# Dilated attention on one core: the output gate's product placed ahead of the head's long minimum on VectorE, and its high and low parts one step later

## The chip, the core and the metric

The kernel runs on one core of one Trainium2 chip. Its time is the device time of one execution in microseconds (us). Engines are called TensorE, VectorE, ScalarE and GpSimd; the rows of the profile call them PE (PEld for its weight loads), DVE, ACT and POOL, and SP the queue that issues most transfers.

## What is computed

Two transformer blocks over 512 tokens of width 1024, all in fp32. The change lies in the last attention of the second block, a causal dilated attention with 4 heads of width 128, where each head has three query sets against the same keys (windows of 128 tokens at a stride of 1, 512 at 4 and 2048 at 16), and a gated output:

```python
for g, (window, dilation) in enumerate(DILATED_GROUPS):       # (128, 1), (512, 4), (2048, 16)
    o_g, l_g = dilated_window_attention(q[:, :, g], k, v, window, dilation)
    outs.append(o_g)
    lses.append(l_g)
wts = jax.nn.softmax(jnp.stack(lses, axis=0), axis=0)
o = jnp.einsum('gbsh,gbshd->bshd', wts, jnp.stack(outs, axis=0))
y = o.reshape(Bsz, S, B_VW) * jax.nn.silu(z.astype(jnp.float32))
return y.astype(h.dtype) @ w_out
```

Weighting three softmaxes by their denominators is one softmax over the three sets of logits together. So the kernel takes, for a query, one minimum of the negated logits over all three sets, one exponential with one sum, adds the three parts key by key, and divides.

## The kernel before

**Matrix products.** Every large product is made of three: both factors are split into a high part (fp32r) and a low part (value minus high part), and TensorE adds high by high, high by low and low by high. Weights come in slabs of 128x2048 through one queue; ScalarE makes the high part of a slab, GpSimd the low part (a subtraction, whole or in quarters, L547 and L564).

**The stage of the change.** It handles 16 units, 4 heads h by 4 tiles t of 128 queries; unit 4h+t has (t+1)*128 keys. Each engine's program goes over steps 0 to 19, and its order is written out by hand. Unit u goes through this pipeline:

1. TensorE, step u: the three sets of logits (`d_logits`, L1341), into one of two groups of three PSUM banks. It waits until the minimum of unit u-2 is taken.
2. VectorE, step u: mask and minimum (`unit_least`, L2430, rows of L2448). From 384 elements for t=0 to 1280 for t=3, the head's long minimum. Its result `negmax` releases ScalarE.
3. ScalarE, step u: the exponential with its sum (L1916), in place in one of four buffers `prob3`.
4. GpSimd, step u: two additions that bring the three sets together (L704 and L706, semaphore `w_sum`). At steps 8, 9, 12 and 13 a quarter of a weight slab's low part stands ahead of them (L564).
5. VectorE, step u+2: reciprocal of the sum and normalising (`unit_probs`, L2455, rows of L2460 and L2462). At steps with `step % 4` 0 or 3 it stands ahead of that step's minimum, else behind.
6. TensorE, step u+3: transposes (L887), into bank 6; ScalarE copies them out (L1527).
7. TensorE, step u+4: the product with the values (rows of L715 with `prob3T,v`), into a quarter of bank 7. After t=3 bank 7 holds a whole head.

At steps 7, 11, 15 and 19, where TensorE has written t=3 of head h, VectorE makes the gated output: `prob_y`, the product of bank 7 and the gate `z3T` (L2476, semaphore `at_y`), then its high part (a cast, L2478) and its low part (a subtraction, L2479, semaphore `at_lo`). TensorE waits for `at_y` before it writes the next head into bank 7, and for `at_lo` before `head_products` (L1355), the product of a head with the output weights. These begin at step 16 on TensorE, between the last units' work, and go on behind step 19; then comes the rest of the program, among it the gate of the last addition.

On VectorE an instruction on whose result the next one depends is followed by a wait (`link`). All queues are in order.

Of the kernel before, what the change touches and what calls it, by code (L numbers as in the profile page):

```python
# [21 lines left out]
ALU = mybir.AluOpType  # L22
# [5 lines left out]
S = 512  # L28
# [131 lines left out]
LAG_T, LAG_OUT = 3, 4  # L160
# [35 lines left out]
def word_of(u):  # L196

    return 4 * (u % 4)
# [27 lines left out]
def _program(nc, A, ctx):  # L226
# [3 lines left out]
    def place(name, kib, words, dtype=F32, parts=P):  # L230
        return nc.alloc_sbuf_tensor_at(name, [parts, words], dtype, offset=SB0 + int(kib * 1024))

    def arena(name, kib, words, dtype=F32, parts=P):
        return place(name, ARENA + kib, words, dtype, parts)

    def sem(name):
        return ctx.enter_context(nc.semaphore(name))
# [104 lines left out]
    k3T, z3T = arena("k3T", 24, 4 * S), arena("z3T", 40, 4 * S)  # L342
# [9 lines left out]
    prob_y = place("prob_y", 84, S)  # L352
    y3_hi, y3_lo = place("y3_hi", 64, 4 * S, F32R), place("y3_lo", 72, 4 * S, F32R)

    banks = ctx.enter_context(nc.psum_tensor("banks", [P, 8, 512], F32))
# [23 lines left out]
    at_tr, at_trc, at_out, at_hi, at_lo = (sem(n) for n in ("probs_T", "probs_T_copied", "attn_out", "attn_hi", "attn_lo"))  # L379
    selected = sem("selected")  # L380
    sums_made, st_sl = sem("sums_constants"), sem("stick_sp_lo")
    at_y = sem("attn_bank_read")
# [1541 lines left out]
    def _(dve):  # L1924
        links = [0]

        def link(ins):

            links[0] += 1
            ins.then_inc(chain_v, 1)  # L1930
            dve.wait_ge(chain_v, links[0])
# [80 lines left out]
        U_C, U_A, U_D = 0, 16, 48  # L2012
# [45 lines left out]
        for step in range(16 + LAG_OUT):  # L2058
# [10 lines left out]
            if (step - LAG_OUT) % 4 == 3 and step >= LAG_OUT:  # L2069
                h = (step - LAG_OUT) // 4  # L2070
# [240 lines left out]
        for step in range(4 + 2):  # L2311
            if step < 4:
                h = step
# [5 lines left out]
            if step >= 2:  # L2319
                h = step - 2  # L2320
# [5 lines left out]
            if 1 <= step <= 4:  # L2326
                h = step - 1
# [6 lines left out]
                for t in range(NT):  # L2334
                    i4 = slice(4 * t + h, 4 * t + h + 1)
                    y = o2[:, t * D + h * 256:t * D + (h + 1) * 256]
                    dve.scalar_tensor_tensor(out=y, in0=banks[:, 4 + t, 0:256], scalar=den_inv[:, i4], in1=y, op0=ALU.mult,
                                             op1=ALU.mult).then_inc(m_h, 1)
            if step >= 2:
                h = step - 2  # L2340
# [89 lines left out]
        def unit_least(step):  # L2430
            u, t = U_D + step, step % 4
            n = (t + 1) * P
            n0 = min(n, 256)
            b = word_of(u)
            dve.wait_ge(at_log, u + 1)
            dve.wait_ge(at_tr, u - 3)
            buf, b0 = prob3[u % 4], 3 * (u % 2)
            if t == 3:
                parts = [(buf[:, 256:256 + 1280], flat[:, b0 * 512 + 256:b0 * 512 + 1536], dil[:])]
            elif t == 2:  # L2440
                parts = [(buf[:, S - 256:S], banks[:, b0, 0:256], dil[:, 0:256]),
                         (buf[:, S:S + 2 * n].rearrange("p (w c) -> p w c", w=2), banks[:, b0 + 1:b0 + 3, 0:n],
                          dil[:, 256:].rearrange("p (w c) -> p w c", w=2)[:, :, S - n:S])]
            else:
                parts = [(buf[:, S - n:S + 2 * n].rearrange("p (w c) -> p w c", w=3), banks[:, b0:b0 + 3, 0:n],
                          dil[:].rearrange("p (w c) -> p w c", w=5)[:, 0:5:2, 256 - n:256])]
            for i, (packed, logits, mask) in enumerate(parts):
                ins = dve.tensor_tensor_reduce(out=packed, in0=logits, in1=mask, scale=-scale_c,  # L2448
                                               scalar=3.0e38 if i == 0 else negmax[:, b:b + 1], op0=ALU.add, op1=ALU.min,
                                               accum_out=negmax[:, b + i:b + i + 1])  # L2450
                if i < len(parts) - 1:
                    link(ins)
            ins.then_inc(at_neg, 1)

        def unit_probs(step):  # L2455
            u, t = U_D + step - 2, (step - 2) % 4
            n = (t + 1) * P
            b, buf = word_of(u), prob3[u % 4]
            dve.wait_ge(at_exp, u + 1)
            link(dve.reciprocal(inverse[:, b:b + 1], total[:, b:b + 1]))  # L2460
            dve.wait_ge(w_sum, 2 * (step - 1))
            dve.tensor_scalar(buf[:, S:S + n], buf[:, S:S + n], inverse[:, b:b + 1], None, ALU.mult).then_inc(at_norm, 1)  # L2462

        for step in range(16 + LAG_OUT):
            probs_first = step % 4 in (0, 3)
            if probs_first and 2 <= step <= 17:
                unit_probs(step)
            if step < 16:
                unit_least(step)
            if not probs_first and 2 <= step <= 17:  # L2470
                unit_probs(step)
            if (step - LAG_OUT) % 4 == 3 and step >= LAG_OUT:
                h = (step - LAG_OUT) // 4
                y, hi, lo = prob_y[:], y3_hi[:, h * S:(h + 1) * S], y3_lo[:, h * S:(h + 1) * S]
                dve.wait_ge(at_out, U_D + 4 * h + 4)
                dve.tensor_tensor(y, banks[:, 7, :], z3T[:, h * S:(h + 1) * S], ALU.mult).then_inc(at_y, 1)  # L2476
                dve.wait_ge(at_y, h + 1)
                link(dve.tensor_copy(hi, y))  # L2478
                dve.tensor_tensor(lo, y, hi.bitcast(F32), ALU.subtract).then_inc(at_lo, 1)  # L2479
# [39 lines left out]
```

## Time and profile before

| | |
|---|---|
| median of 3 runs | 1568.92 us (1567.63 to 1568.95) |
| the profiled execution's own time | 1567.16 us |
| its span in the trace | 1565.4 us |
| TensorE busy | 1529.0 us, 98% of the span |
| VectorE, ScalarE, GpSimd busy | 700.2, 596.7, 693.3 us |
| the granted TensorE clock | 9 tenths or more in all 40 slices |
| the stage of the change | from about 1437 to 1490 us of the span |

The page sums up one execution. Beside it the trace gives instructions in order of time, groups by line, who waited for whom, and the chain of work that ended last. In the list of groups, long times such as GpSimd's 4.6 us for a whole slab's low part lie beside TensorE's work. Times in rows are counted from the start of the span.

### The profile page before, as it was taken

Reading aid. Unit: us, or ns where it says so; the run is one execution under the profiler, and the core shown is the slowest. Engines: PE = TensorE matmul, PEld = TensorE weight load, DVE = VectorE, ACT = ScalarE, POOL = GpSimd, SP = SyncE. Lnnn points to the kernel's source line nnn. Section 1 sums busy time; section 2 is a strip of 40 time slices with the busy share of each in tenths; the row PEclk is TensorE's granted clock in tenths of the full one; section 3 lists DMA queues with packets and bytes.
Section 4 is the critical chain, followed back from the end, with each engine's and each line's share of the span. In section 5 each row is a group of like instructions: output and inputs, shape, how many; then the busy total and the mean of one; then the engine's idle time right before and its main releaser. Section 6 shows DMA issues by size and latency. Waiting matters only on the chain.

```text
span 1565.4 us, 19693 instructions
## 1 busy us (share of the span) xinstructions
PE 1529.0 (98%) x7585; PEld 1252.2 (80%) x7585; DVE 700.2 (45%) x1147; ACT 596.7 (38%) x908; POOL 693.3 (44%) x312
## 2 busy tenths in 40 slices
PE   7999999999999999999999999999999999999898
PEld 6877966868888888888888887888878888887687
DVE  4157855382243326656655005630035346445733
ACT  5353245573223315221222114422344444455452
POOL 5423365233555545534444344444432434454632
PEclk9999999999999999999999999999999999999999
DMA  7323311102333332333332225443421232322021
GB/s 233 112 75 112 105 54 48 41 21 76 87 97 100 114 108 68 108 107 86 102 107 81 108 82 70 98 106 91 126 68 54 81 108 81 95 81 81 28 69 67
DMA packets 144966, 138.26 MB, mean 88 GB/s; under 512 B 7760, under 2 KB 118224, under 8 KB 144892
## 3 DMA queue, kind: packets, MB, share of 16 engines
q1 hardware_dynamic: 140676, 130.79, 29.0%
q10 hardware_dynamic: 4216, 6.45, 1.3%
q8 instruction: 51, 0.84, 0.2%
q14 instruction: 23, 0.19, 0.0%
HBM read 135.09 MB, written 2.13 MB: 88 GB/s over the span
## 4 chain that ended last, share of the span: by engine, by line
PE 89%; DVE 3%; ACT 3%; POOL 3%; issue 1%; DMA 1%; SPq 0%; DVEq 0%; ACTq 0%; POOLq 0%
PE banks L715 86%; POOL w_lo L564 2%; PE banks L741 2%; PE banks L887 1%; DMA raw<-in_w_mem_kv 1%; ACT w_hi L1427 0%; PE banks L1303 0%; DVE prob L2448 0%; POOL prob L704 0%; DVE resid L2212 0%; ACT k L1854 0%; ACT junk L1693 0%; POOL prob L706 0%; ACT junk L1686 0%; DVE head_ms L2410 0%
## 5 line engine op out<-in xcount | busy, mean ns | idle before, releaser
L547 POOL TENSOR_TENSOR w_lo<-raw,w_hi 128x2048 fp32r<-128x2048 f32 x104 | 481.3, 4628 | 602.3 <-ACT w_hi L1427 602.3
L715 PE MATMUL banks<-h_hi,w_hi 128*128 128x512 f32 (+1 forms) x904 | 348.0, 385 | 2.4 <-DVE h_lo L1991 0.9
L715 PE MATMUL banks<-h_hi,w_lo 128*128 128x512 f32 (+1 forms) x904 | 340.4, 377 | 0.0
L715 PE MATMUL banks<-h_lo,w_hi 128*128 128x512 f32 (+1 forms) x904 | 340.1, 376 | 0.0
L1427 ACT ACTIVATE w_hi<-raw 128x2048 fp32r<-128x2048 f32 x126 | 238.8, 1896 | 214.8 <-PE banks L715 209.4
L715 PEld LDWEIGHTS banks<-h_hi,w_hi 128*128 128x128 f32 x904 | 169.9, 188 | 42.5 <-issue 9.7
L715 PE MATMUL banks<-w_hi,h_hi 128*128 128x512 f32 (+1 forms) x544 | 199.3, 366 | 0.0
L715 PE MATMUL banks<-w_hi,h_lo 128*128 128x512 f32 (+1 forms) x544 | 198.1, 364 | 0.0
L715 PE MATMUL banks<-w_lo,h_hi 128*128 128x512 f32 (+1 forms) x544 | 198.1, 364 | 0.0
L715 PEld LDWEIGHTS banks<-h_hi,w_lo 128*128 128x128 f32 x904 | 169.7, 188 | 32.2
L715 PEld LDWEIGHTS banks<-h_lo,w_hi 128*128 128x128 f32 x904 | 170.0, 188 | 29.0
L564 POOL TENSOR_TENSOR w_lo<-raw,w_hi 128x512 fp32r<-128x512 f32 x84 | 113.2, 1367 | 96.1 <-ACT w_hi L1427 91.0
L715 PEld LDWEIGHTS banks<-w_hi,h_hi 128*128 128x128 f32 x544 | 102.7, 189 | 16.7 <-issue 0.9
L715 PEld LDWEIGHTS banks<-w_hi,h_lo 128*128 128x128 f32 x544 | 102.6, 189 | 16.4
L715 PEld LDWEIGHTS banks<-w_lo,h_hi 128*128 128x128 f32 x544 | 102.7, 189 | 15.8
L2253 DVE TENSOR_TENSOR f_lo<-ff_prod,f_hi 128x512 f32 x22 | 102.8, 4675 | 4.3 <-DVE f_hi L2251 2.9
L1717 ACT ACTIVATE ff_sig<-banks 128x512 f32<-128x512 f32 x22 | 13.2, 600 | 175.8 <-PE banks L715 175.8
L1972 DVE TENSOR_REDUCE meansq<-sumsq 128x1 f32<-128x2 f32 (+4 forms) x19 | 2.9, 153 | 151.1 <-ACT junk L1686 130.4
L715 PE MATMUL banks<-w_hi,f_lo 128*128 128x512 f32 x176 | 68.5, 389 | 0.0
L715 PE MATMUL banks<-w_hi,f_hi 128*128 128x512 f32 x176 | 68.5, 389 | 0.0
L715 PE MATMUL banks<-w_lo,f_hi 128*128 128x512 f32 x176 | 68.5, 389 | 0.0
L1666 ACT ACTIVATE gate<-banks,col 128x512 f32<-128x512 f32 x24 | 16.5, 689 | 130.5 <-PE banks L715 130.5
(310 smaller groups left out, 2330.9 us busy)
## 6 DMA issues: line engine op xcount, KB each, us to landing
raw<-in_w_in SPq DMA_DIRECT2D x56, 512.0 KB, 4.0
raw<-in_w_ffn_in SPq DMA_DIRECT2D x44, 512.0 KB, 4.8
raw<-in_w_in_a SPq DMA_DIRECT2D x32, 512.0 KB, 5.7
raw<-in_w_ffn_out SPq DMA_DIRECT2D x22, 512.0 KB, 4.0
raw<-in_w_ple_gate SPq DMA_DIRECT2D x16, 512.0 KB, 4.6
raw<-in_w_in_b SPq DMA_DIRECT2D x16, 512.0 KB, 4.3
raw<-in_w_mem_kv SPq DMA_DIRECT2D x8, 512.0 KB, 5.7
raw<-in_w_out SPq DMA_DIRECT2D x8, 512.0 KB, 3.6
```

What stands on the lines that cost most here:

```text
L547: pool.tensor_tensor(slot_of(w_lo, slot), slot_of(raw, slot), slot_of(w_hi, slot).bitcast(F32), ALU.subtract).then_inc(lo_made, 1)
L564: ins = pool.tensor_tensor(w_lo[:, c], raw[:, c], w_hi[:, c].bitcast(F32), ALU.subtract)
L715: return pe.matmul(out, lhsT, rhs, start=start, stop=stop, **kw)
L741: ins = pe.transpose(banks[:, transposed_bank(name, k), t * P:(t + 1) * P], rows(t)[:, k * P:(k + 1) * P], const("ident"))
L887: ins = pe.transpose(banks[:, 6, kt * P:(kt + 1) * P], src[:, kt * P:(kt + 1) * P], const("ident"))
L1427: act.activation(slot_of(w_hi, slot, words), slot_of(raw, slot, words), ACT.Copy).then_inc(hi_made, 1)
L1666: act.activation(gate[slot][:], banks[:, 2 * slot, :], ACT.Sigmoid, bias=col[:, ds(V_BGATE + KD * (s % 3) + ft, 1)]).then_inc(ev_a, 1)
L1717: act.activation(ff_sig[:], banks[:, 2 * slot, :], ACT.Sigmoid).then_inc(ev_a, 1)
L1972: link(dve.tensor_reduce(meansq[:, c], pieces, AX_X, ALU.add))
L2253: dve.tensor_tensor(lo, ff_prod[:], hi.bitcast(F32), ALU.subtract).then_inc(lo_ffn, 1)
```

## The change

The product moves from behind the long minimum of steps 7, 11 and 15 to ahead of it, and the cast and the subtraction move to the end of the next step: behind the minimum of step 8 and of step 12, and behind the normalising of step 16. The last head, at step 19, has no minimum and keeps its order. From the second head on, the product also waits for `at_lo` of the head before, since it overwrites `prob_y`.

```diff
--- before.py
+++ after.py
@@ -2465,15 +2465,19 @@
             probs_first = step % 4 in (0, 3)
             if probs_first and 2 <= step <= 17:
                 unit_probs(step)
+            if (step - LAG_OUT) % 4 == 3 and step >= LAG_OUT:
+                h = (step - LAG_OUT) // 4
+                dve.wait_ge(at_out, U_D + 4 * h + 4)
+                if h:
+                    dve.wait_ge(at_lo, 8 + h)
+                dve.tensor_tensor(prob_y[:], banks[:, 7, :], z3T[:, h * S:(h + 1) * S], ALU.mult).then_inc(at_y, 1)
             if step < 16:
                 unit_least(step)
             if not probs_first and 2 <= step <= 17:
                 unit_probs(step)
-            if (step - LAG_OUT) % 4 == 3 and step >= LAG_OUT:
-                h = (step - LAG_OUT) // 4
+            if step in (8, 12, 16, 16 + LAG_OUT - 1):
+                h = 3 if step > 16 else step // 4 - 2
                 y, hi, lo = prob_y[:], y3_hi[:, h * S:(h + 1) * S], y3_lo[:, h * S:(h + 1) * S]
-                dve.wait_ge(at_out, U_D + 4 * h + 4)
-                dve.tensor_tensor(y, banks[:, 7, :], z3T[:, h * S:(h + 1) * S], ALU.mult).then_inc(at_y, 1)
                 dve.wait_ge(at_y, h + 1)
                 link(dve.tensor_copy(hi, y))
                 dve.tensor_tensor(lo, y, hi.bitcast(F32), ALU.subtract).then_inc(at_lo, 1)
```

Only VectorE's order differs. On VectorE, steps 7 and 8 (and in the same way 11 and 12): L2448 is the minimum, `prob_182` to `prob_185` are the four buffers of units with t = 0 to 3, L2460 and L2462 the normalising.

```order
+L2473 TENSOR_TENSOR prob_y<-banks,z3T 128x512
 L2448 ISA prob_185,negmax<-banks,dil 128x1280
 L2448 ISA negmax 128x1
-L2476 TENSOR_TENSOR prob_y<-banks,z3T 128x512
-L2478 CAST y_hi<-prob_y 128x512
-L2479 TENSOR_TENSOR y_lo<-prob_y,y_hi 128x512
 L2460 RECIPROCAL inverse<-total 128x1
 L2462 TENSOR_SCALAR prob_184<-prob_184,inverse 128x384
 L2448 ISA prob_182,negmax<-banks,dil 128x384
 L2448 ISA negmax 128x1
+L2482 CAST y_hi<-prob_y 128x512
+L2483 TENSOR_TENSOR y_lo<-prob_y,y_hi 128x512
```

The product now precedes the long minimum; the normalising of t=2 and the first minimum of the next head follow the long minimum directly, and the cast and the subtraction stand behind them.

On VectorE, steps 15 to 17, behind the last long minimum, as the change has it:

```order
 L2460 RECIPROCAL inverse<-total 128x1
 L2462 TENSOR_SCALAR prob_184<-prob_184,inverse 128x384
+L2482 CAST y_hi<-prob_y 128x512
+L2483 TENSOR_TENSOR y_lo<-prob_y,y_hi 128x512
 L2460 RECIPROCAL inverse<-total 128x1
 L2462 TENSOR_SCALAR prob_185<-prob_185,inverse 128x512
```

The cast and the subtraction of the third head, which stood ahead of these rows, now stand between the last two normalisings.

## Rows read from the trace of the kernel before

**Rows 1.** The page: busy time by engine; the chain that ended last, by engine.
```profile
PE 1529.0 (98%) x7585; PEld 1252.2 (80%) x7585; DVE 700.2 (45%) x1147; ACT 596.7 (38%) x908; POOL 693.3 (44%) x312
...
PE 89%; DVE 3%; ACT 3%; POOL 3%; issue 1%; DMA 1%; SPq 0%; DVEq 0%; ACTq 0%; POOLq 0%
```

**Rows 2.** Chain that ended last, from 1451 to 1483 us: start us, us, what.
```profile
1452.60 1.49 DVE prob L2448
...
1455.67 1.36 POOL prob L704
...
1462.18 0.74 POOL prob L706
...
1463.07 0.89 issue
1463.96 1.48 DVE prob L2448
...
1475.31 1.48 DVE prob L2448
```

**Rows 3.** VectorE in order of time: start, duration, line, what [idle before <-releaser].
```profile
1445.69 0.42 DVE L2462 TENSOR_SCALAR prob<-prob,inverse 128x384 f32<-128x384 f32 x1 [0.94 <-POOL prob L706]
...
1454.02 0.69 DVE L2476 TENSOR_TENSOR prob_y<-banks,z3T 128x512 f32<-128x512 f32 x1
1454.74 0.43 DVE L2478 CAST y_hi<-prob_y 128x512 fp32r<-128x512 f32 x1
1455.20 0.69 DVE L2479 TENSOR_TENSOR y_lo<-prob_y,y_hi 128x512 fp32r<-128x512 f32 x1
1455.81 0.15 DVE L2460 RECIPROCAL inverse<-total 128x1 f32<-128x1 f32 x1
1456.00 1.23 DVE L2462 TENSOR_SCALAR prob<-prob,inverse 128x384 f32<-128x384 f32 x1
1457.15 0.55 DVE L2448 CUSTOM_DVE_ANT_1 prob<-banks,dil 128x384 f32<-128x384 f32 x1
...
1458.70 0.65 DVE L2462 TENSOR_SCALAR prob<-prob,inverse 128x512 f32<-128x512 f32 x1
...
1463.01 1.02 DVE L2462 TENSOR_SCALAR prob<-prob,inverse 128x256 f32<-128x256 f32 x1 [0.75 <-POOL prob L706]
...
1480.61 0.49 DVE L2462 TENSOR_SCALAR prob<-prob,inverse 128x512 f32<-128x512 f32 x1 [0.62 <-POOL prob L706]
```

**Rows 4.** TensorE in order of time, same columns.
```profile
1452.51 1.06 PE L715 MATMUL banks<-prob3T,v 128*128 128x128 f32 x8
...
1458.12 1.89 PE L715 MATMUL banks<-k3T,q3T 128*128 128x256 f32 x6
1459.85 0.60 PE L887 MATMUL banks<-sq,prob 128*128 128x128 f32 x4
...
1463.21 1.06 PE L715 MATMUL banks<-prob3T,v 128*128 128x128 f32 x8
...
1466.19 0.46 PE L715 MATMUL banks<-prob3T,v 128*128 128x128 f32 x2 [1.04 <-DVE prob_y L2476]
...
1468.63 0.55 PE L887 MATMUL banks<-sq,prob 128*128 128x128 f32 x3 [0.68 <-DVE prob L2462]
...
1481.51 0.60 PE L887 MATMUL banks<-sq,prob 128*128 128x128 f32 x4
```

**Rows 5.** GpSimd in order of time, same columns.
```profile
1446.25 1.28 POOL L704 TENSOR_TENSOR prob<-prob 128x512 f32<-128x512 f32 x1 [0.66 <-ACT prob L1916]
...
1467.01 1.34 POOL L704 TENSOR_TENSOR prob<-prob 128x512 f32<-128x512 f32 x1 [2.32 <-ACT prob L1916]
...
1495.27 4.62 POOL L547 TENSOR_TENSOR w_lo<-raw,w_hi 128x2048 fp32r<-128x2048 f32 x1 [14.76 <-ACT w_hi L1427]
```

**Rows 6.** Line 2253 of VectorE, another low part, in the feed-forward: duration ns min/median/max.
```profile
L2253 DVE TENSOR_TENSOR f_lo<-ff_prod,f_hi x22: 1224/4832/5021, 622.6 to 845.7; 128x512 f32 x22
```

**Rows 7.** Who waited for whom, 1451 to 1483 us: total us, times, longest.
```profile
PE banks L887 <- DVE prob L2462: 2.6, 3, 1.3
...
PE banks L715 <- DVE prob_y L2476: 1.6, 3, 1.0
```

## The prediction

> **What bounds the kernel now.** I read the page first. TensorE is busy for 98% of the span and makes 89% of the chain that ended last [rows 1]: over the whole program only what keeps TensorE waiting counts. The stage of the change is one of the few places where it does wait, so next come the waits between 1451 and 1483 us. There TensorE stands 2.6 us for a normalising on VectorE and 1.6 us for the gate's product, three times each [rows 7]. It looks as if an earlier product would pay. The chain of that stretch says otherwise. Followed back in time, it does not run through the product. It runs from the long minimum (1452.60) through ScalarE's exponential to GpSimd's window sums (1455.67), over GpSimd's sums and slab quarters without a gap to the sum that ends at 1462.92, over the normalising of the t=1 unit, and into the next long minimum (1463.96) [rows 2]. The next turn ends in the long minimum of 1475.31 [rows 2]. The two turns take 11.36 and 11.35 us. So the long minimum is a link of the binding chain, and what is set ahead of it on VectorE moves the whole turn; what stood behind it did not. That is the heart of the forecast. Times below are against this profiled execution, 1567.16 us, which stands 1.76 us under the median of the runs.
>
> **The first product.** Before, the long minimum of step 7 starts at 1452.60 [rows 2]. In the changed order VectorE must first wait for the values' product of t=3, eight matmuls from 1452.51 for 1.06 us, so to 1453.57 [rows 4]; with 0.04 us for the signal (an estimate) the gate's product starts at 1453.61. It holds the engine for 0.61 us: its duration of 0.69 us is that of the subtraction, behind which the next instruction starts 0.61 us later (1455.20 to 1455.81) [rows 3]. The minimum starts at 1454.22, **1.62 us late**. Nothing hides this, since the exponential, the sums and the next long minimum are all queued behind it.
>
> **The second and third product.** Here VectorE comes from the normalising of t=1, which starts at 1463.01 and takes 1.02 us [rows 3], while TensorE's values' product of the head ends at 1463.21 + 1.06 = 1464.27 [rows 4]. Taken so, the product would wait 0.3 us. I expect no wait, because TensorE gets there sooner: before, its transposes of 1459.85 stood behind logits that ran from 1458.12 [rows 4], though their normalising was over at 1459.35 [rows 3]. The logits come sooner once the normalising of t=2 does (next part), so this piece can start some 0.45 us sooner, which covers the 0.3. What is left is the product itself: **2 x 0.61 = 1.22 us**. The added wait for `at_lo` costs nothing, since that subtraction is a whole turn earlier on the same queue.
>
> **What comes free.** Cast and subtraction, 1.07 us from 1454.74 to 1455.81 [rows 3], leave the place behind the long minimum. The normalising of t=2 then starts about 1.8 us sooner after the minimum (product, cast and subtraction gone) and runs before GpSimd's sum, so it takes its 0.42 us and not 1.23 us [rows 3]. That removes most of TensorE's waits for it (0.68 us at 1468.63, say) and for the product (1.04 us at 1466.19) [rows 4]. None of it is on the chain, which in that time is at GpSimd: I count it as zero. If the cover (GpSimd's unbroken run of sums and quarters) were gone, these waits would be worth up to 4.2 us, the first rival.
>
> **The low part now meets GpSimd.** From the start of the long minimum: 1.42 us to the next instruction (1452.60 to 1454.02), reciprocal 0.19, normalising 0.34 (0.42 less 0.08, by which 1456.00 + 1.23 passes the next start, 1457.15), the short minimum 0.48 (0.55 less 0.07, as 1.49 us become 1.42), cast 0.46 [rows 2, 3]. The subtraction starts at 2.89 and ends at 3.58 us. GpSimd's sum starts at 3.05 us (1463.96 to 1467.01) [rows 2, 5]. They overlap by 0.53 us. That such pairs block each other a row shows: the feed-forward's low part, the same form, takes a median of 4832 ns beside GpSimd's subtraction of a whole slab, and 0.69 us here with GpSimd all but idle [rows 3, 6]. In the trace of before the two overlapped by 0.22 us (1455.20 + 0.69 against 1455.67), and the sum took 1.34 to 1.36 us instead of 1.28 [rows 2, 3, 5]: 0.06 us, so the first 0.16 us of an overlap are free. Of 0.53 us there remain 0.37, 0.31 more than before; I take 0.3. Two sums that start a turn are hit (units 3 and 7); in the third turn no short minimum lies between, and the subtraction is over at 3.10 us. **2 x 0.3 = 0.6 us.** Bounds: nothing, if GpSimd starts first and VectorE waits (its next minimum has slack until GpSimd's quarter is over), and 0.69 us a time, the whole subtraction. The nearest row is the overlap measured here.
> The Trainium skill, "SBUF — State Buffer", section "Who interferes with whom", has the rule: a VectorE instruction with two SBUF inputs contends with a GpSimd instruction that reads SBUF, and who issues first keeps the ports for its whole length while the other fully blocks. By this rule the overlap of 0.22 us should have cost 0.22 us, and the row shows 0.06; by the rule the new one costs 0.53 us a time and the sum would be 3.5 us.
>
> **The end of the stage.** Behind the last long minimum TensorE's final transposes start at 1481.51, 6.20 us after its start [rows 2, 4]. In the new order that place waits for the last normalising alone. It starts 5.30 us after the minimum, held by GpSimd's sums, and takes 0.49 us (to 1481.10) [rows 3]; with 0.06 us for the signal the transposes start at 5.85 us. The work that pushed them to 6.20, queued behind the t=2 normalising, is done sooner. **Gain 0.35 us.** The last head keeps its order. Behind the stage TensorE is again the bound, and GpSimd stands idle for 14.76 us before its next slab [rows 5], so weights and transfers move along with no new wait. No transfer's place in a queue changes.
>
> **Sum:** 1.62 + 1.22 + 0.6 - 0.35 = 3.09 us slower: 1570.25 us for a profiled execution, **1572.0 us** against the median.
>
> **Rivals.**
> *Not slower: TensorE was the true bound and the chain through GpSimd has slack.* Then the waits of [rows 7] are what counts, and the change takes them away: 1.6 + 2.6 = 4.2 us faster, 1564.7 us. For it: the waits are real, and the product does release bank 7 sooner. Against: GpSimd's sums follow each other without a gap for seven microseconds of each turn of 11.35 us, and the long minimum waits for them. It decides if the long minimum of step 11 starts less than 11.36 us after that of step 7.
> *Each product waits as the first does.* If TensorE is not sooner at the second and third head, 0.3 us twice more: 3.7 us slower, 1572.6 us. For it: in the trace TensorE is the later one there.
> *Full blocking between the low part and the sum,* in the kernel's own numbers 0.53 us twice in place of 0.3: 3.55 us slower, 1572.5 us. For it: the 4832 ns of the feed-forward's low part [rows 6]. The rule of the Trainium skill, "SBUF — State Buffer", "Who interferes with whom", is this case.
> *The low part costs nothing,* because GpSimd's sum wins the start: 2.5 us slower, 1571.4 us. The margin is 0.16 us (2.89 against 3.05).
> *The t=1 normalising slips in before GpSimd's next sum.* It takes 1.02 us at 1463.01, though the longer t=2 form took 0.42 without GpSimd [rows 3]. If the new spacing lets it go first, 0.65 us come back in each of two turns: 1.8 us slower, 1570.7 us. Against: exponentials come earlier, so GpSimd's next sum stands ready sooner.
>
> **How the numbers follow.** Forecast (3.09 us) 0.36; TensorE was the bound 0.04; each product waits 0.20; full blocking 0.15; low part free 0.15; normalising slips in 0.08; other mishaps, half above and half below, 0.02. A difference of 0.2%, 3.14 us, is about what a measurement of this kernel can tell from no change. The forecast stands at this bound: of its 0.36 I put 0.15 beyond it. Slower: 0.15 + 0.20 + 0.15 + 0.01 = 0.51 -> 0.50. Faster: 0.04. Same: the rest, 0.46. The range takes in the four cases from 1570.7 to 1572.6; both sides get about the scatter of the shown runs (1.3 us between lowest and highest), less below, where the least likely case stands: 1570.2 to 1573.6 us. Only the first rival and part of the extremes lie outside, under 2 in 10.
>
> **What would show it.** The long minimum of step 7 at about 1454.2 us behind a product at 1453.6; turns from long minimum to long minimum of about 12.3 us; a sum of t=3 that takes 1.6 to 1.7 us on GpSimd; TensorE's waits for the product gone, new ones for the t=3 normalising; the stage's last transposes near 1484.6 us. The forecast is wrong if the turns stay at 11.35 us, or if the first long minimum is not late.

## The result, and the profile after

| | before | changed |
|---|---|---|
| median of 20 runs each, taken together | 1568.93 us (1567.19 to 1569.52) | 1571.8 us (1570.29 to 1572.52) |
| ratio of the changed kernel to the one before | | 1.0019, 95% interval 1.0013 to 1.0026 |
| the profiled execution's time, its span | 1567.16 us, 1565.4 us | 1571.99 us, 1570.2 us |

The change makes the kernel 2.9 us slower in the medians, and the interval of the ratio lies wholly above 1. The page shows next to nothing of it:

```profile
PE 1531.7 (98%) x7585; PEld 1253.4 (80%) x7585; DVE 699.6 (45%) x1147; ACT 596.9 (38%) x908; POOL 693.8 (44%) x312
...
PE 89%; ACT 3%; DVE 3%; POOL 3%; issue 2%; DMA 0%; ACTq 0%; DVEq 0%; POOLq 0%
```

Beside the lines of [rows 1] these show nearly the same shares, and TensorE 2.7 us busier. The two spans differ by 4.8 us, and not all of that is the change: 1.89 us are there when the stage begins. Before reading on, one other place has to be taken out. These are eight matmuls far ahead of the stage, in TensorE's order of time, in the kernel before and in the changed one:

```profile
1157.04 2.42 PE L715 MATMUL banks<-qk2T 128*128 128x512 f32 x8 [2.49 <-DVE wts L2318]
```
```profile
1157.28 4.06 PE L715 MATMUL banks<-qk2T 128*128 128x512 f32 x8 [2.50 <-DVE wts L2318]
```

and the five microseconds around them in the kernel before and in the changed one (busy us with counts for PE, PEld, DVE, ACT, POOL, then the granted TensorE clock, the DMA share, GB/s):

```profile
1157.00:1162.00 5.00, 4.96 (x21) 3.85 (x22) 1.49 (x1) 3.03 (x8) 3.49 (x6) 1.00 0.00 0
```
```profile
1157.00:1162.00 5.00, 4.72 (x12) 2.95 (x13) 0.78 (x2) 3.27 (x8) 3.73 (x6) 0.66 0.00 0
```

Behind a wait of 2.5 us the granted clock of TensorE is on average 0.66 over this stretch in the changed kernel's execution and 1.00 in the other's; microsecond by microsecond it stands at 0.50, the lower level of 1.2 GHz, from 1158 to 1160 us. In the chain 84 matmuls take 21.39 us here and not 19.76. The profiled executions of other kernels fall on either side in the same way, and the runs lie in two groups: of 20 of the kernel before, 8 lie between 1567.2 and 1567.7 us and 12 between 1568.9 and 1569.5, and of the changed kernel's 8 up to 1571.0 and 12 from 1571.7. The change, which begins nearly 300 us later, has no part in it, and it fits the 1.76 us between the profiled execution of before and its median. So I compare inside the stage, where both traces have the full clock.

**The stage.** I count from the long minimum of step 3 (1443.19 before, 1445.08 after), which nothing moved precedes, to the last transposes. VectorE after, in order of time, with the three long minima and what stands around them:

```profile
1455.49 0.69 DVE L2473 TENSOR_TENSOR prob_y<-banks,z3T 128x512 f32<-128x512 f32 x1 [1.94 <-PE banks L715]
1456.10 1.48 DVE L2448 CUSTOM_DVE_ANT_0 prob<-banks,dil 128x1280 f32<-128x1280 f32 x1
...
1457.70 0.42 DVE L2462 TENSOR_SCALAR prob<-prob,inverse 128x384 f32<-128x384 f32 x1
1458.04 0.55 DVE L2448 CUSTOM_DVE_ANT_1 prob<-banks,dil 128x384 f32<-128x384 f32 x1
...
1458.51 0.42 DVE L2482 CAST y_hi<-prob_y 128x512 fp32r<-128x512 f32 x1
1458.97 0.69 DVE L2483 TENSOR_TENSOR y_lo<-prob_y,y_hi 128x512 fp32r<-128x512 f32 x1
...
1461.71 1.40 DVE L2462 TENSOR_SCALAR prob<-prob,inverse 128x512 f32<-128x512 f32 x1 [1.10 <-POOL prob L706]
...
1466.78 1.00 DVE L2462 TENSOR_SCALAR prob<-prob,inverse 128x256 f32<-128x256 f32 x1 [1.44 <-POOL prob L706]
1467.70 0.68 DVE L2473 TENSOR_TENSOR prob_y<-banks,z3T 128x512 f32<-128x512 f32 x1
1468.30 1.48 DVE L2448 CUSTOM_DVE_ANT_0 prob<-banks,dil 128x1280 f32<-128x1280 f32 x1
...
1480.49 1.47 DVE L2448 CUSTOM_DVE_ANT_0 prob<-banks,dil 128x1280 f32<-128x1280 f32 x1
```

The first product waits 1.94 us for TensorE and its long minimum starts 11.02 us after that of step 3; before it was 9.41. The second product follows the t=1 normalising without a wait, as forecast. A turn, from one long minimum to the next, now takes 12.20 and 12.19 us, before 11.36 and 11.35 [rows 2]. The t=2 normalising takes 0.42 us in place of 1.23 [rows 3], which does not shorten the turn.

GpSimd after, at the sums of t=3:

```profile
1459.16 1.64 POOL L704 TENSOR_TENSOR prob<-prob 128x512 f32<-128x512 f32 x1 [3.30 <-ACT prob L1916]
...
1471.36 1.64 POOL L704 TENSOR_TENSOR prob<-prob 128x512 f32<-128x512 f32 x1 [2.92 <-ACT prob L1916]
...
1483.54 1.27 POOL L704 TENSOR_TENSOR prob<-prob 128x512 f32<-128x512 f32 x1 [2.91 <-ACT prob L1916]
```

The first two take 1.64 us, against 1.34 to 1.36 [rows 2, 5]; the low part overlaps each by 0.5 us (1458.97 + 0.69 against 1459.16). The third meets no low part and takes 1.27 us.

TensorE after, at the end of the stage, and who waited for whom between 1451 and 1486 us (total, times, longest):

```profile
1486.27 0.66 PE L887 MATMUL banks<-sq,prob 128*128 128x128 f32 x4 [0.74 <-DVE prob L2462]
```
```profile
PE banks L887 <- DVE prob L2462: 2.1, 3, 1.0
...
PE banks L715 <- DVE negmax L2448: 1.7, 2, 0.9
```

The last transposes stand 5.78 us behind the last long minimum; before it was 6.20 (1481.51 less 1475.31). TensorE's wait for the product [rows 7] is gone. In its place it waits for the long minimum, which now comes late. From the long minimum of step 3 to the last transposes it is 41.19 us after and 38.32 before: **2.87 us** = 1.61 + 0.84 + 0.84 - 0.42.

### The profile page after: what moved, and what is told of

It is laid out like the page before. It is cut to its first block, busy times and chain, and to the rows that moved or that the text cites. A ratio compares the mean times of both kernels' runs of the same rounds, so it can differ in the third digit from the quotient of the medians.

```text
span 1570.2 us, 19696 instructions
## 1 busy us (share of the span) xinstructions
PE 1531.7 (98%) x7585; PEld 1253.4 (80%) x7585; DVE 699.6 (45%) x1147; ACT 596.9 (38%) x908; POOL 693.8 (44%) x312
## 4 chain that ended last, share of the span: by engine, by line
PE 89%; ACT 3%; DVE 3%; POOL 3%; issue 2%; DMA 0%; ACTq 0%; DVEq 0%; POOLq 0%
PE banks L715 86%; PE banks L741 2%; POOL w_lo L564 1%; PE banks L887 1%; ACT w_hi L1427 1%; POOL prob L704 1%; PE banks L1303 0%; DMA onehot<-in_c_onehot 0%; POOL prob L706 0%; DVE resid L2212 0%; ACT k L1854 0%; DVE prob L2448 0%; ACT junk L1693 0%; ACT junk L1686 0%; DVE head_ms L2410 0%
## 5 line engine op out<-in xcount | busy, mean ns | idle before, releaser
L715 PE MATMUL banks<-h_hi,w_hi 128*128 128x512 f32 (+1 forms) x904 | 348.0, 385 | 2.4 <-DVE h_lo L1991 0.9
L715 PE MATMUL banks<-h_hi,w_lo 128*128 128x512 f32 (+1 forms) x904 | 340.4, 377 | 0.0
L715 PE MATMUL banks<-h_lo,w_hi 128*128 128x512 f32 (+1 forms) x904 | 340.1, 376 | 0.0
L715 PEld LDWEIGHTS banks<-h_hi,w_hi 128*128 128x128 f32 x904 | 169.9, 188 | 42.3 <-issue 9.7
L715 PE MATMUL banks<-w_hi,h_hi 128*128 128x512 f32 (+1 forms) x544 | 199.3, 366 | 0.0
L715 PE MATMUL banks<-w_hi,h_lo 128*128 128x512 f32 (+1 forms) x544 | 198.2, 364 | 0.0
L715 PE MATMUL banks<-w_lo,h_hi 128*128 128x512 f32 (+1 forms) x544 | 198.1, 364 | 0.0
L715 PEld LDWEIGHTS banks<-h_hi,w_lo 128*128 128x128 f32 x904 | 169.7, 188 | 32.2
L715 PEld LDWEIGHTS banks<-h_lo,w_hi 128*128 128x128 f32 x904 | 170.0, 188 | 29.1
L715 PEld LDWEIGHTS banks<-w_hi,h_hi 128*128 128x128 f32 x544 | 102.7, 189 | 16.8 <-issue 0.9
L715 PEld LDWEIGHTS banks<-w_hi,h_lo 128*128 128x128 f32 x544 | 102.6, 189 | 16.2
L715 PEld LDWEIGHTS banks<-w_lo,h_hi 128*128 128x128 f32 x544 | 102.7, 189 | 15.9
L715 PE MATMUL banks<-w_hi,f_lo 128*128 128x512 f32 x176 | 68.5, 389 | 0.0
L715 PE MATMUL banks<-w_hi,f_hi 128*128 128x512 f32 x176 | 68.5, 389 | 0.0
L715 PE MATMUL banks<-w_lo,f_hi 128*128 128x512 f32 x176 | 68.5, 389 | 0.0
```

The source lines that it names most:

```text
L715: return pe.matmul(out, lhsT, rhs, start=start, stop=stop, **kw)
```

## The experiments

Each run's numbers are read in the same way: "first long minimum" is the time from the long minimum of step 3 to that of step 7, "tail" the time from the last long minimum to the last transposes, and "stage" the whole, 38.32 us before. These are from one trace of each kernel. The ratio is taken over all runs, against the kernel before on the same chip, and is not that of the medians.

| kernel | first long minimum | turns | tail | stage, against before | ratio (95%) |
|---|---|---|---|---|---|
| before | 9.41 | 11.36, 11.35 | 6.20 | 38.32 | |
| the change | 11.02 | 12.20, 12.19 | 5.78 | +2.87 | 1.0019 (1.0013 to 1.0026) |
| product early only | 11.02 | 11.86, 11.84 | 5.78 | +2.18 | 1.0011 (1.0002 to 1.0020) |
| parts late only | 9.42 | 11.82, 11.80 | 6.26 | +0.98 | 1.0008 (0.9999 to 1.0017) |
| first head as before | 9.42 | 12.31, 12.19 | 5.79 | +1.39 | 1.0005 (0.9996 to 1.0014) |
| parts ahead of the short minimum | 11.03 | 11.83, 11.83 | 5.78 | +2.15 | 1.0012 (1.0003 to 1.0021) |
| quarters moved, before | 9.40 | 10.70, 11.05 | 7.18 | +0.01 | 1.0000 (0.9991 to 1.0009) |
| quarters moved, the change | 11.02 | 11.38, 11.38 | 6.69 | +2.15 | 1.0012 (1.0003 to 1.0021) |
| quarters moved, parts late | 9.41 | 10.17, 10.15 | 7.19 | -1.40 | 0.9999 (0.9990 to 1.0008) |
| quarters moved, parts next | 9.42 | 9.90, 10.69 | 7.04 | -1.27 | 0.9995 (0.9986 to 1.0004) |
| quarters spread, before | 9.41 | 11.05, 11.04 | 6.59 | -0.23 | 0.9999 (0.9990 to 1.0008) |
| quarters spread, the change | 11.02 | 11.38, 11.38 | 5.78 | +1.24 | 1.0008 (0.9999 to 1.0017) |
| quarters spread, parts late | 9.40 | 10.80, 10.16 | 6.28 | -1.68 | 0.9993 (0.9984 to 1.0002) |
| quarters spread, filled | 9.41 | 10.81, 10.16 | 6.30 | -1.64 | 0.9985 (0.9976 to 0.9994) |

The ratios have the two groups of runs mixed in: 9 of 11 runs of "parts late only" lie in the upper one, and 2 of 11 of "first head as before", so the second has the smaller ratio and the longer stage. Group against group, by the medians of each, the first is 0.96 and 0.97 us slower than before, for a stage of +0.98, and "product early only" 2.07 in the lower group (8 of 11 runs), for +2.18. So the stage is the better measure of these kernels, save where the clock falls inside it (experiments 7 and 8).

**1. Product early, cast and subtraction in the old place.** Against the change:

```diff
-            if step in (8, 12, 16, 16 + LAG_OUT - 1):
-                h = 3 if step > 16 else step // 4 - 2
+            if step in (7, 11, 15, 19):
+                h = (step - LAG_OUT) // 4
```

> Only the product stands ahead of the long minimum; cast and subtraction stay at their old step, right behind it. Theory (the long minimum is a link of the chain, and the low part holds GpSimd's sum when it meets it): the first long minimum starts 1.6 us late, the turns from long minimum to long minimum are 11.35 + 0.6 = 11.95 us and not 12.2, because the subtraction is over 0.5 us before the sum starts; the last transposes about 5.8 us behind the last long minimum. In all 1.6 + 1.2 - 0.4 = 2.4 us slower than before. Rival (the late parts are what costs, by what they meet): no slower than before. Rival (TensorE's waits count): faster than before.

The first long minimum is 1.6 us late as expected, and the sum of t=3 is back at 1.28 us. The turns are 11.86 and 11.84 us where 11.95 was expected, and the stage is 2.18 us longer where 2.4 was. The product ahead of the minimum costs 0.5 us a turn and the first head's wait 1.6; both rivals fall.

**2. Parts late, product in the old place.** Against the change, the product's block moves back behind the long minimum:

```diff
-            if (step - LAG_OUT) % 4 == 3 and step >= LAG_OUT:
-                ...
-                dve.tensor_tensor(prob_y[:], banks[:, 7, :], z3T[:, h * S:(h + 1) * S], ALU.mult).then_inc(at_y, 1)
             if step < 16:
                 unit_least(step)
             if not probs_first and 2 <= step <= 17:
                 unit_probs(step)
+            if (step - LAG_OUT) % 4 == 3 and step >= LAG_OUT:
+                ...
+                dve.tensor_tensor(prob_y[:], banks[:, 7, :], z3T[:, h * S:(h + 1) * S], ALU.mult).then_inc(at_y, 1)
```

> The product stays behind the long minimum; only cast and subtraction move to the next step, behind the short minimum. Theory: nothing stands ahead of the long minimum, so the first one is on time. Cast (from 3.05 us after the long minimum) and GpSimd's sum start together; who waits is open, but the chain loses at most some 0.3 us a turn, and the turns are 11.35 to 11.65 us; the last transposes come 0.4 us sooner behind the last long minimum. In all between 0.4 us faster and 0.3 us slower than before: no difference that can be measured. Rival (the late parts cost, by the ports): over 1 us slower, with turns over 12 us.

A miss: turns of 11.8 us, 0.46 more than before where 0.3 was the most I allowed, and a stage 1.0 us longer. VectorE's low part and GpSimd's additions show why:

```profile
1458.25 1.65 DVE L2483 TENSOR_TENSOR y_lo<-prob_y,y_hi 128x512 fp32r<-128x512 f32 x1
```
```profile
1457.85 1.50 POOL L704 TENSOR_TENSOR prob<-prob 128x512 f32<-128x512 f32 x1 [1.69 <-ACT prob L1916]
1459.43 1.06 POOL L706 TENSOR_TENSOR prob<-prob 128x256 f32<-128x256 f32 x1
```

The cast, still running at 1457.85, stretches the first addition from 1.28 to 1.50 us. The low part then waits for the end of that addition (1459.35) and does its work at the start of the second, which takes 1.06 us where it took 0.73 or 0.74 before. One low part lost about 1 us, and GpSimd's chain 0.22 + 0.33 us, less the 0.06 of before: 0.49 us, against 0.46 measured. Here whoever comes second waits for the rest of the first, but for some 0.15 us (the cast overlaps the addition by 0.37 us and lengthens it by 0.22), and the debt passes on to what follows.

**3. The first head as before, the others changed.**

```diff
-            if (step - LAG_OUT) % 4 == 3 and step >= LAG_OUT:
+            if step in (11, 15, 19):
...
+            if step == 7:
+                dve.wait_ge(at_out, U_D + 4)
+                dve.tensor_tensor(prob_y[:], banks[:, 7, :], z3T[:, 0:S], ALU.mult).then_inc(at_y, 1)
-            if step in (8, 12, 16, 16 + LAG_OUT - 1):
-                h = 3 if step > 16 else step // 4 - 2
+            if step in (7, 12, 16, 19):
+                h = (7, 12, 16, 19).index(step)
```

> As the change, but the first head's product, cast and subtraction stand behind the long minimum of step 7 as before. Theory: that minimum is on time (the change had it 1.6 us late), the first turn is 11.35 + 0.6 = 11.95 us, the second 12.2 us as in the change; in all 2.87 - 1.6 - 0.25 = 1.0 us slower than before. Rival (the wait for TensorE at the first head is made up later in the stage): as slow as the change, 2.9 us.

The first long minimum is on time and 1.5 us of the 2.9 are gone, so that wait is not made up later. But the first turn is 12.31 us and not 11.95, and the stage 1.39 us longer and not 1.0. VectorE and TensorE at the second product:

```profile
1464.97 1.01 DVE L2462 TENSOR_SCALAR prob<-prob,inverse 128x256 f32<-128x256 f32 x1 [0.76 <-POOL prob L706]
1466.25 0.69 DVE L2473 TENSOR_TENSOR prob_y<-banks,z3T 128x512 f32<-128x512 f32 x1 [0.26 <-PE banks L715]
```
```profile
1465.15 1.06 PE L715 MATMUL banks<-prob3T,v 128*128 128x128 f32 x8
```

Here the product waits for the values' product of t=3 (1465.15 + 1.06 = 1466.21). It starts 1.28 us behind the start of the normalising, where the long minimum stood 0.95 us behind it before and the product stands 0.92 us behind it in the change: a wait of some 0.34 us. It is the rival "each product waits as the first does", in the one turn that has the old order ahead of it. In the change itself that piece of TensorE ends 11.55 us behind the long minimum, here 11.66, and the normalising starts 0.27 us later than before, so the wait is not there.

**4. Cast and subtraction ahead of the short minimum.** The block of the change at steps 8 and 12 moves ahead of `unit_least`:

```diff
+            if step in (8, 12, 16, 19):
+                h = (8, 12, 16, 19).index(step)
+                ...
             if step < 16:
                 unit_least(step)
             if not probs_first and 2 <= step <= 17:
                 unit_probs(step)
-            if step in (8, 12, 16, 16 + LAG_OUT - 1):
-                ...
```

> As the change, but cast and subtraction stand ahead of the short minimum of steps 8 and 12, which takes 0.48 us. Theory (the sum of t=3 is held by the subtraction that it meets): the subtraction starts at 2.41 and ends at 3.10 us after the long minimum, the sum at 3.05, so the sum takes 1.27 to 1.30 us and not 1.64; the turns are 11.95 us and not 12.2; in all 2.4 us slower than before, 0.5 less than the change. Rival (the sum is longer for another reason): it stays at 1.64 us, and the turns at 12.2.

```profile
1456.74 0.69 DVE L2479 TENSOR_TENSOR y_lo<-prob_y,y_hi 128x512 fp32r<-128x512 f32 x1
```
```profile
1457.41 1.27 POOL L704 TENSOR_TENSOR prob<-prob 128x512 f32<-128x512 f32 x1 [3.29 <-ACT prob L1916]
```

The low part ends at 1457.43, the sum starts at 1457.41 and takes 1.27 us; the turns are 11.83 us, where 11.95 was expected. With nothing else in the change touched, cast and subtraction 0.48 us earlier take 0.36 us out of each turn. That settles the overlap as the cause of the longer sum.

**5 to 8. GpSimd's slab quarters out of the run of sums.** If the chain runs through GpSimd, the turn must shorten when work is taken from there, and what the change frees on TensorE must then begin to count.

```diff
-            if step in (8, 9, 12, 13):
-                lo_quarter(BASE["wout3"] + 1, (8, 9, 12, 13).index(step))
+            if step in (11, 15):
+                lo_quarter(BASE["wout3"] + 1, (11, 15).index(step))
...
+        for quarter in (2, 3):
+            lo_quarter(BASE["wout3"] + 1, quarter)
         split_lo(BASE["wout3"] + 2, BASE["pp1"] + 1)
```

(In these kernels the lines from GpSimd's on stand two lower: L717 is the L715 of before, L889 the L887.)

> The kernel before, with GpSimd's four slab quarters taken off the run of sums: steps 8, 9, 12, 13 become steps 11 and 15 (ahead of their sums, where GpSimd stands idle for 2.3 us) and two behind the last sum. Theory (the chain runs through GpSimd's sums and quarters): the turns of 11.36 us lose up to 2 x 1.24 us, until TensorE's waits for the product and the t=2 normalising take over as the bound; turns of 10 to 10.8 us, in all 1 to 2 us faster than before. Rival (GpSimd's run is not on the chain): turns stay at 11.35 us.

> The change, with the quarters moved in the same way. Theory: with GpSimd's cover thinner, the time that the change frees behind the long minimum counts for a part, so its turns fall by more than those of the kernel before: from 12.2 us to between 10.8 and 11.5. The first long minimum is still 1.6 us late. In all 0.8 to 2 us slower than before, and its distance to the kernel before with moved quarters 1.5 to 2.5 us, not 2.9. Rival (the product costs its 0.6 us a turn whatever bounds): the same 2.9 us between the two.

> Quarters moved, the product behind the long minimum, cast and subtraction one step later. Theory: the first long minimum is on time, nothing stands ahead of the long minimum, and the t=2 normalising runs before GpSimd's sum; the turns are the shortest of all, 9.8 to 10.5 us, and the whole 1.5 to 3 us faster than before. Rival (the clash of low part and sums, which cost 0.46 us a turn without moved quarters, costs the same here): no faster than the kernel before with moved quarters.

Here cast and subtraction are placed as in experiment 2. In the last of the four the same block stands at steps 8, 12 and 16 ahead of `unit_least`, with the product behind the long minimum:

> Quarters moved, the product behind the long minimum, cast and subtraction behind the t=2 normalising and ahead of the short minimum. The subtraction starts at 3.0 us after the long minimum, just ahead of GpSimd's sum at 3.05, and holds it by some 0.4 to 0.5 us; the short minimum comes 1.07 us later than with the parts behind it. Theory: turns between those of the other two orders, in all 1 to 2.5 us faster than before. Rival (the later short minimum is what TensorE then waits for): no faster than with the parts one step later.

The turns say yes: 11.36 becomes 10.70 and 11.05 in the old order, 12.20 becomes 11.38 in the change's, and 10.17 with the parts late. The old order's turn now runs through VectorE and TensorE. Its second turn is the longer one because the quarter at step 11 meets the cast, which takes 0.77 us and not 0.43. In "parts next" the low part starts 0.07 us ahead of the sum in the first head, and the sum takes 1.76 us; in the other two it starts 0.06 and 0.18 us behind the sum and takes 1.76 and 1.64 us itself. The change falls by 0.8 us a turn, the old order by 0.5 on average, and the distance between the two stages is 2.14 us, no longer 2.87. So the time that the change frees is real; it lay under GpSimd's run. The change still loses, since its product now waits for TensorE at every head:

```profile
1466.82 0.69 DVE L2475 TENSOR_TENSOR prob_y<-banks,z3T 128x512 f32<-128x512 f32 x1 [2.23 <-PE banks L717]
```

The kernel's time, though, did not follow: all three ratios of the orders that were to be 1 us faster or more include 1, and their stages are +0.01, -1.40 and -1.27 us. Two causes show. The tail is 7.0 to 7.2 us, since two quarters stand behind the last sum and meet the last normalising; that eats the whole gain of the old order. And in both profiled executions with a shorter stage the granted clock falls behind TensorE's last wait. TensorE and the window from 1480 to 1485 us, with the parts late:

```profile
1478.42 0.61 PE L717 MATMUL banks<-prob3T,v 128*128 128x128 f32 x4
...
1481.85 1.11 PE L889 MATMUL banks<-sq,prob 128*128 128x128 f32 x4 [2.11 <-DVE prob L2464]
1482.75 1.49 PE L717 MATMUL banks<-prob3T,v 128*128 128x128 f32 x6
```
```profile
1480.00:1485.00 5.00, 3.15 (x13) 2.96 (x14) 1.39 (x1) 0.60 (x1) 2.92 (x3) 0.68 0.12 33
```

The transposes take 1.11 us and not 0.66, six matmuls 1.49 us and not 0.83; from 1482 to 1485 us the clock stands at 0.50. What the shorter turns won, the clock took back. The runs bear it out: of "parts next" three lie at 1566.1 to 1566.3 us, 1.1 us below the lower group of before (median 1567.34) as its stage would have it, and seven at 1567.3 to 1567.9; of "parts late" none lies below 1567.3. That each of these runs had such a fall is inferred from its time, since only one execution of each was profiled.

**9 to 12. The quarters spread, and TensorE's last wait filled.** Three quarters go ahead of the sums of steps 7, 11 and 15, where GpSimd waits for ScalarE, and the fourth behind the last normalising:

```diff
+            if step in (7, 11, 15):
+                lo_quarter(BASE["wout3"] + 1, (7, 11, 15).index(step))
...
+        pool.wait_ge(at_norm, 48 + 16)
+        lo_quarter(BASE["wout3"] + 1, 3)
```

> The kernel before, with GpSimd's slab quarters at steps 7, 11 and 15, and the fourth behind the last normalising (GpSimd waits for it), so that no quarter meets that normalising. Theory: turns as with the moved quarters (10.7 and 11.05 us), the last transposes 6.2 us behind the last long minimum as before and not 7.2; in all 1 us faster than before. Rival (the quarter of step 7 or 15 holds the first or last sum): no faster.

A miss: 0.23 us off the stage, not 1. The quarter of step 7 holds the cast (0.78 us and not 0.43), which pushes the low part onto the sum; the sums of t=3 take 1.69 to 1.72 us, the turns 11.05 and the tail 6.59.

> The change, with the quarters spread in the same way. Theory: turns of 11.38 us as with the moved quarters, last transposes 5.8 us behind the last long minimum and not 6.7; in all 1.2 us slower than before and 2.2 us slower than the kernel before with spread quarters. Rival: as above.

As expected in turns, tail and stage (+1.24 us). The distance to the old order was to be 2.2 us and is 1.47, because that order gained less.

> Spread quarters, the product behind the long minimum, cast and subtraction one step later. Theory: turns of 10.16 us, last transposes about 6.2 us behind the last long minimum; TensorE's last wait falls from 2.1 to about 1.2 us, and the granted clock stays at full speed behind it; in all 2 to 2.7 us faster than before. Rival (the clock falls behind the shorter wait too): 0.5 to 1 us faster at most, with the matmuls behind the wait stretched as in the run with moved quarters.

```profile
1480.00:1485.00 5.00, 3.80 (x25) 3.06 (x24) 0.49 (x1) 0.80 (x2) 2.56 (x3) 1.00 0.04 11
```

The wait is 1.20 us and the clock in the window is 1.00. The stage is 1.68 us shorter, less than expected since the first turn is 10.80. The ratio of 0.9993 just includes no difference; 10 of the 11 runs lie in the upper group, 1.55 us below that of before.

> As the last, with one tile of the second head's product with the output weights (0.69 us on TensorE) taken from step 19 to step 18, ahead of the last transposes, where TensorE waits. Theory: the wait shrinks by 0.69 us and that work is gone from behind it: 0.6 us faster than the version without it, 2.5 to 3.3 us faster than before. Rival (the transposes come later by what is put ahead of them): no faster than without.

```diff
                 head_products(0, (3,))
+                head_products(1, (0,))
             if step == 19:
-                head_products(1, range(2))
+                head_products(1, (1,))
```
```profile
1481.85 0.66 PE L889 MATMUL banks<-sq,prob 128*128 128x128 f32 x4 [0.54 <-DVE prob L2465]
```

The last transposes start 6.30 us behind the last long minimum, against 6.28 without this step, and the wait is 0.54 us: that work is done inside it. This version has a median of 1566.69 us (11 runs) against 1568.81, a ratio of 0.9985 (0.9976 to 0.9994): faster than the kernel before by 2.1 us in the medians, and by 2.4 and 2.2 us group against group, less than the 2.5 to 3.3 expected. The change's own median, from another series, is 5.1 us higher. It keeps one idea of the change, cast and subtraction one step later, and leaves the product behind the long minimum.

## Why the prediction was right

The time, 1572.0 us, was met within 0.2 us; the sum was 3.09 us and the stage shows 2.87. That the medians agree so closely is in part luck: 12 of 20 runs of either kernel lie in the upper group, and with another share in it, as in experiment 1, a median moves by more than 1 us. The terms of the sum hold each on their own:

- **The long minimum is a link of the chain.** Shown. The first one was to be 1.62 us late and was 1.61; it starts behind a product that waits for TensorE until 1455.49, 10.41 us after the long minimum of step 3, as 1453.61 was to be against 1443.19 (10.42). Experiments 2 and 3, which leave that minimum in its place, have it on time.
- **2 x 0.61 us for the later products, without a wait.** The product holds VectorE for 0.60 us and follows the normalising directly. That TensorE's coming sooner is what spares the wait, experiment 3 bears out: there it is not sooner and the product waits 0.34 us. But by how much was mis-sized. In the change its piece ends 11.55 us behind the long minimum, 0.12 us sooner than before and not 0.45, since its transposes wait 0.98 us for a t=3 normalising that takes 1.40 us in place of 0.65. The rest of the 0.3 us is covered because the longer sum makes VectorE's own t=1 normalising 0.27 us later, which the prediction did not reckon; the margin left is 0.05 us. In experiments 1 and 4, where the sum is not longer, TensorE is 0.47 to 0.49 us sooner. There the turn grows by only 0.47 to 0.50 us: 0.60 for the product, less 0.06 to 0.08 for the sum that the old overlap no longer lengthens and the work behind it, 0.03 for a shorter t=1 normalising (1.00 us and not 1.02), and 0.01 to 0.02 between the long minimum and the sum.
- **2 x 0.3 us for the low part on GpSimd's sum.** The sum takes 1.64 us, 0.28 to 0.30 more than before. Experiment 4 takes the overlap away and the sum is 1.27 us. Full blocking from the first moment, the rival of 0.53 us each, is not what the sum shows (0.37 us over the undisturbed 1.27 with an overlap of 0.50). The Trainium skill, "SBUF — State Buffer", "Who interferes with whom", says that the second comer fully blocks. Experiment 2's low part, 1.65 us for work of 0.69 us, agrees; but the first 0.13 us or so of a GpSimd addition beside VectorE's low part or cast cost nothing in any trace here, and there the measurement decides.
- **Less 0.35 us at the end.** It was 0.42; the 0.07 us more is the last sum, 1.27 us without its overlap, where 1.34 was reckoned.
- **What comes free is worth nothing.** The t=2 normalising did fall to 0.42 us and TensorE's wait for the product did go, and the turn did not shorten. Experiments 5 to 8 show that this time counts when GpSimd's run is shorter.

The turns were to be about 12.3 us and were 12.2: 0.60 us for the product and 0.28 for the sum, less 0.04 for the shorter normalising and the earlier sum, is the 0.84 by which they grew. What the prediction missed lies outside the sum: it named a wait for the t=3 normalising, which came (0.98 us), but not the waits for the long minimum (1.7 us in all), and it did not see what the 1.76 us between the profiled execution and the median were made of. The measured ratio, 1.0019, lies just inside 0.2%, the case that had 0.46; slower beyond it had 0.50. The prediction took 0.2% for about what can be told from no change, but the interval, 1.0013 to 1.0026, tells this smaller difference from none.

## What to carry to other kernels

When a wait looks worth removing, follow the chain before moving an instruction: here both waits on TensorE were real, neither was on the chain, and the product was moved in front of the one instruction that was. On VectorE, mind where an instruction with two inputs in SBUF, or a cast, lands against GpSimd's work: half a microsecond earlier cost nothing, as moved it cost 0.3 us each time, and the debt went to the chain. And where the gain of a shorter stage does not arrive in the kernel's time, look at the granted clock behind TensorE's longest remaining wait.

## What I had not expected of the hardware

The granted clock of TensorE can fall behind a short wait. At 1157 us, behind a wait of 2.49 or 2.50 us, it fell in 7 of the 14 profiled executions (0.66 or 0.67 on average over 5 us, 0.50 in between, which is 1.2 GHz), and the eight matmuls behind it took 4.06 us in the changed kernel's against 2.42 in that of before. Inside the stage it fell to 0.66 and 0.68 over 5 us behind waits of 1.96 and 2.11 us in the two runs with moved quarters and the product behind the long minimum, while behind waits of 0.54 to 1.64 us in the same stage it stayed at 1.00. The length of the wait alone does not decide: with the same wait at 1157 us the clock stayed up in the other 7, and in two executions (first head as before, and quarters spread with parts late) it fell at 317 us behind a wait of 0.56 and 0.55 us, where TensorE had been working on small matmuls with gaps, and 16 matmuls took 4.07 us, against 2.38 in the kernel before:

```profile
317.63 4.07 PE L715 MATMUL banks<-stick_a,bv 128*64 128x512 f32 x16 [0.56 <-POOL stick_a L601]
```

Such a fall costs 1.6 to 1.7 us, more than half of what the change costs, and that is the distance between the two groups in which the runs of every kernel here lie. Each of the nine profiled executions with a fall at 1157 or at 317 us is the slower kind for its kernel, and none has both. Whether closing the wait at 1157 us would bring more runs into the lower group was not tried; it would not touch the place at 317 us.
